# A hybrid decoder step: how x is loaded and transposed ahead of the first projection

### Which function is being tuned?

```python
D_MODEL = 1024; SEQ = 512; DEC_BATCH = 8; DEC_SEQ = 8
...
x_ext = jnp.concatenate([shift_prev[l][:, None].astype(x.dtype), x], axis=1)
proj = jnp.einsum("btd,dc->btc", x_ext, w_cat)          # w_cat: 1024 x 2560
att_in = proj[:, 1:, :N_ATT_COLS]
rw_cur = proj[:, 1:, N_ATT_COLS:]
rw_prev = proj[:, :-1, N_ATT_COLS:]
rw = rw_cur + (rw_prev - rw_cur) * mu
...
att = window_attention_banded(q, k, v, sinks)           # prompt; sample: with its cache
rw_out, wkv_l, v_first = rwkv7_time_mix(rw, wkv_prev[l], v_first, wt, l)
mixed = jnp.concatenate([att.astype(x.dtype), rw_out.astype(x.dtype)], -1) @ wt["w_o"][l]
x = layer_norm(ALPHA * x + mixed, wt["ln1_g"][l], wt["ln1_b"][l])
ffn = routed_moe(x, wt["w_router"], wt["router_bias"], wt["w_gate"][l], wt["w_up"][l], wt["w_down"][l])
x = layer_norm(ALPHA * x + ffn, wt["ln2_g"][l], wt["ln2_b"][l])
```

### What does the change do?

The five x tiles get a staging buffer each (two beyond the weight ring's six buffers, three in the area of later temporaries), and ScalarE issues all five loads at once. The transposes of tiles 0, 2 and 4 go to banks 3 and 4, those of tiles 1 and 3 to banks 5 and 6. TensorE transposes tiles 0 and 1, issues the first half of projection tile 0, transposes tiles 2 to 4, and then issues the second half. SyncE loads the identity alone ahead of the first weight tile, and the parameters after it; it loads weight tile 1 after tile 1's transposes, and tiles 2 and 3, the router and the LoRA weights after the transposes of all five tiles. Semaphore counts follow.

```diff
--- before.py
+++ after.py
@@ -200,7 +200,7 @@
         mixA = v3(o_mixa, 4, NT)
         ring = v4(o_ring, RING, KT, P)
 
-        xst = [v2(o_ring + n * D, D) for n in (6, 7, 5, 4)]
+        xst = [v2(o_ring + 6 * D, D), v2(o_ring + 7 * D, D)] + [v2(o_temp + n * D, D) for n in range(3)]
         R4, K4, V4, A4, B4, SG4, G4 = (v3(o_rwkv + n * 4 * NT, 4, NT) for n in range(7))
         WA, GL = A4[:, 0, :], A4[:, 1, :]
         u = o_u
@@ -399,6 +399,8 @@
         def hsum_bank(n):
             return bank_of["hsum", n] if n < 6 else 6
 
+        X_LOAD = ("ld_rows0", "ld_rows1", "ld_rows2", "ld_rows3", "ld_bulk")
+
         def par_rows(p):
             return slice(64 * p, 64 * p + 64)
 
@@ -432,8 +434,7 @@
 
         @block.sync
         def _(sp):
-            sp.dma_start(ident, i_["consts"][:, 0:P]).then_inc(sem("ld_first"), 16)
-            sp.dma_start(par, i_["params"][:, :]).then_inc(sem("ld_first"), 16)
+            sp.dma_start(ident, i_["consts"][:, 0:P]).then_inc(sem("ld_ident"), 16)
 
             def load_win(ct):
                 if ct >= RING:
@@ -442,17 +443,19 @@
                   .then_inc(sem(f"win{ct % RING}"), 16)
 
             load_win(0)
+            sp.dma_start(par, i_["params"][:, :]).then_inc(sem("ld_const"), 16)
+            sp.wait_ge(sem("xt_ps"), 4)
             load_win(1)
-            sp.wait_ge(sem("xt_ps"), 4)
+            sp.wait_ge(sem("xt_ps"), 10)
             load_win(2)
             load_win(3)
-            sp.wait_ge(sem("xt_ps"), 8)
             sp.dma_start(wr, i_["w_router"].rearrange("(k p) e -> p k e", p=P)).then_inc(sem("ld_lora"), 16)
             sp.dma_start(LW[0:64, :], i_["decay_w2"][0]).then_inc(sem("ld_lora"), 16)
             sp.dma_start(LW[64:128, :], i_["aaa_a2"][0]).then_inc(sem("ld_lora"), 16)
             sp.dma_start(GW, i_["gate_g2"][0]).then_inc(sem("ld_lora"), 16)
             load_win(4)
             load_win(5)
+            sp.wait_ge(sem("ld_const"), 16)
             sp.dma_start(v2(o_const + P, NCONST - P), i_["consts"][:, P:NCONST]).then_inc(sem("ld_const"), 16)
             sp.dma_start(kc, i_["cache_k"][0].rearrange("b w h d -> w b (h d)")).then_inc(sem("ld_bulk"), 16)
             sp.dma_start(vc, i_["cache_v"][0].rearrange("b w h d -> w b (h d)")).then_inc(sem("ld_bulk"), 16)
@@ -588,7 +591,7 @@
                     sp.dma_start(o_["y_rows"][i * P:i * P + r, :], x1b[0:r, i, :]).then_inc(sem("out"), 16)
                 sp.wait_ge(sem("out"), 16 * (2 + 3 + 5))
             sp.wait_ge(sem("out"), 16 * (2 + 3))
-            sp.wait_ge(sem("ld_rows0"), 112)
+            sp.wait_ge(sem("ld_rows0"), 96)
             sp.wait_ge(sem("ld_rows1"), 64)
             sp.wait_ge(sem("late_out"), 16 * TILES2)
 
@@ -640,7 +643,7 @@
 
                 r = trows(i)
                 if i >= 3:
-                    pool.wait_ge(sem(f"ld_rows{i - 3}"), (112, 64)[i - 3])
+                    pool.wait_ge(sem(f"ld_rows{i - 3}"), (96, 64)[i - 3])
                 pool.dma_start(XB[i % 3][0:r], x1d[i * P:i * P + r, :]).then_inc(sem(f"yab{i % 3}"), 16)
                 for n, dst in ((0, YA), (1, YB)):
                     pool.indirect_dma_start(out=dst[i % 3][0:r], out_offset=None, in_=ysd[:, :],
@@ -728,27 +731,32 @@
         def _(pe):
             mm = pe.matmul
 
-            def transpose_x():
-                for n in range(10):
-                    i, h = n // 2, n % 2
-                    rows = P if i < 4 else 72
-                    if h == 0:
-                        pe.wait_ge(sem(f"ld_rows{i % 4}"), 16 * (i // 4 + 1))
-                    if n == 0:
-                        pe.wait_ge(sem("ld_first"), 32)
-                    if n >= 2:
-                        pe.wait_ge(sem(("xt_act", "xt_dve")[n % 2]), n // 2)
+            def transpose_x(i):
+                rows = P if i < 4 else 72
+                pe.wait_ge(sem(X_LOAD[i]), 16)
+                if i == 0:
+                    pe.wait_ge(sem("ld_ident"), 16)
+                for h in range(2):
+                    if i >= 2:
+                        pe.wait_ge(sem(("xt_act", "xt_dve")[h]), i - 1)
                     for k in range(4):
                         c = (4 * h + k) * P
-                        ins = pe.transpose(ps[:, 5 + n % 2, k * P:k * P + rows], xst[i % 4][0:rows, c:c + P],
+                        ins = pe.transpose(ps[:, 3 + 2 * (i % 2) + h, k * P:k * P + rows], xst[i][0:rows, c:c + P],
                                            ident[0:rows, 0:rows])
                     ins.then_inc(sem("xt_ps"), 1)
-                pe.wait_ge(sem("xt_act"), 5)
-                pe.wait_ge(sem("xt_dve"), 5)
 
             def project(ct):
+                if ct == 0:
+                    transpose_x(0)
+                    transpose_x(1)
                 pe.wait_ge(sem(f"win{ct % RING}"), 16 * (ct // RING + 1))
                 for part, lo, n in (("first", 0, HALF), ("second", HALF, HALF + 72)):
+                    if ct == 0 and part == "second":
+                        for i in range(2, 5):
+                            transpose_x(i)
+                    if ct == 0:
+                        pe.wait_ge(sem("xt_act"), 2 if part == "first" else 5)
+                        pe.wait_ge(sem("xt_dve"), 2 if part == "first" else 5)
                     wait_read(pe, (part, ct))
                     for k in range(KT):
                         ins = mm(ps[:, bank_of[part, ct], 0:n], ring[:, ct % RING, k, :], xT[:, k, lo:lo + n],
@@ -784,7 +792,7 @@
                 pe.transpose(ps[0:NS, 6, 0:P], vT[:, NP_:NT], ident)
                 pe.transpose(ps[:, 6, P:2 * P], kT[:, 4 * P:5 * P], ident)
                 pe.transpose(ps[0:NS, 6, 2 * P:3 * P], kTs, ident).then_inc(sem("kv_ps"), 1)
-                pe.wait_ge(sem("ld_bulk"), 32)
+                pe.wait_ge(sem("ld_bulk"), 48)
                 for h in range(2):
                     pe.wait_ge(sem("kv_tok"), h + 1)
                     for b in range(4):
@@ -849,7 +857,7 @@
 
                 if n == 0:
                     pe.wait_ge(sem("lora_evac"), 12)
-                    pe.wait_ge(sem("ld_const"), 16)
+                    pe.wait_ge(sem("ld_const"), 32)
                 else:
                     pe.wait_ge(sem(("bonus_read", "norm_read")[n % 2]), (n + 1) // 2)
                 pe.wait_ge(sem(("hsum_in_a", "hsum_in_b")[n % 2]), n // 2 + 1)
@@ -861,7 +869,6 @@
                 mm(ps[:, hsum_bank(n), 0:NS], C("blk"), s[:, NP_:NT], start=True, stop=True) \
                     .then_inc(sem("hsum_ps"), 1)
 
-            transpose_x()
             for ct in range(COLT):
                 if 2 <= ct < 8:
                     lora(2 * (ct - 2))
@@ -1151,7 +1158,7 @@
 
                 r = trows(i)
                 if i == 0 and 0 in ks:
-                    pe.wait_ge(sem("ld_bulk"), 48)
+                    pe.wait_ge(sem("ld_bulk"), 64)
                     pe.wait_ge(sem("y_ev"), 2)
                 if i == 1 and 0 in ks:
                     pe.wait_ge(sem("so_ev"), NB + 1)
@@ -1365,17 +1372,13 @@
             T = Tally(act)
             A = act.activation
             for i in range(5):
-                if i == 4:
-                    act.wait_ge(sem("xt_ps"), 2)
-                for t in (range(4) if i == 0 else (4, ) if i == 4 else ()):
-                    src = i_["x_prompt"][0, t * P:(t + 1) * P, :] if t < 4 else i_["xs9"][:, :]
-                    act.dma_start(xst[t % 4][0:src.shape[0], :], src).then_inc(sem(f"ld_rows{t % 4}"), 16)
-                if i >= 1:
-                    for n in ((2 * (i - 1), ) if i < 4 else (6, 8)):
-                        act.wait_ge(sem("xt_ps"), n + 1)
-                        r = 72 if n == 8 else P
-                        T.up(A(xT[:, 0:4, (n // 2) * P:(n // 2) * P + r],
-                               ps[:, 5, :].rearrange("p (k c) -> p k c", c=P)[:, :, 0:r], ACT.Copy), "xt_act")
+                src = i_["x_prompt"][0, i * P:(i + 1) * P, :] if i < 4 else i_["xs9"][:, :]
+                act.dma_start(xst[i][0:src.shape[0], :], src).then_inc(sem(X_LOAD[i]), 16)
+            for i in range(5):
+                act.wait_ge(sem("xt_ps"), 2 * i + 1)
+                r = 72 if i == 4 else P
+                T.up(A(xT[:, 0:4, i * P:i * P + r],
+                       ps[:, 3 + 2 * (i % 2), :].rearrange("p (k c) -> p k c", c=P)[:, :, 0:r], ACT.Copy), "xt_act")
 
             def scale_mix(ct):
                 m = mix_index(ct)
@@ -1384,6 +1387,7 @@
                     act.wait_ge(sem("mixed"), 2 * (m - 1))
                 else:
                     act.wait_ge(sem("zeroed"), 3)
+                    act.wait_ge(sem("ld_const"), 16)
                 mu = par[:, MU + m:MU + m + 1]
                 T.up(A(mixtmp[:, m % 2, 1:1 + HALF], ps[:, bank_of["first", ct], 0:HALF], ACT.Copy, scale=mu), "mix_scaled")
                 act.wait_ge(sem("proj"), 2 * ct + 2)
@@ -1691,13 +1695,13 @@
             T.up(dve.memset(mixtmp[:, :, 0:1], 0.0), "zeroed")
             T.up(dve.memset(kT[:, 0:P], 0.0), "zeroed")
```

(16 more changed lines are left out.)

### What does the profiler show before the change?

The page is one execution under the profiler, slowest core; times in us unless marked ns, Lnnn a source line. Parts: engine busy times, 40 slices in busy tenths (PEclk is TensorE's granted clock), DMA queues, the critical chain, the costliest instruction groups (busy, mean ns, idle before and its releaser), DMA issues.

```text
span 880.0 us, 15637 instructions
## 1 busy us (share of the span) xinstructions
PE 774.0 (88%) x6843; PEld 474.5 (54%) x6843; DVE 365.5 (42%) x684; ACT 181.5 (21%) x396; POOL 69.9 (8%) x84
## 2 busy tenths in 40 slices
PE   4999999999999789987899971999999999999830
PEld 3767776657689679974644541444334433443210
DVE  1100257878644765635774458300000000000976
ACT  1222135354232222241310010111111111111200
POOL 0040000000000000004150001000000000103230
PEclk8999999999979999999999975999999999999975
DMA  9484111000070000000049711799889999999872
GB/s 310 142 306 171 58 49 48 25 1 1 1 230 4 2 16 4 4 3 1 1 147 411 294 36 48 265 430 363 330 339 425 426 418 340 424 404 389 339 244 120
DMA packets 36314, 166.52 MB, mean 189 GB/s; under 512 B 13572, under 2 KB 16132, under 8 KB 29844
## 3 DMA queue, kind: packets, MB, share of 16 engines
q1 hardware_dynamic: 26432, 130.33, 38.7%
q0 software_dynamic: 7280, 25.96, 8.1%
q10 hardware_dynamic: 2532, 9.21, 2.6%
HBM read 143.65 MB, written 21.87 MB: 188 GB/s over the span
## 4 chain that ended last, share of the span: by engine, by line
PE 75%; DVE 11%; DMA 6%; ACT 3%; issue 3%; POOL 1%; POOLq 0%; ACTq 0%; SPq 0%; DVEq 0%
PE ps L1285 18%; PE ps L754 16%; PE ps L1308 9%; PE ps L1165 7%; PE ps L963 2%; PE ps L947 2%; DMA arena<-expert_rows,smalli 2%; PE ps L981 2%; PE ps L935 1%; PE ps L1271 1%; PE ps L801 1%; DVE arena L1797 1%; DMA expert_rows<-arena 1%; PE ps L910 1%; PE ps L773 1%
## 5 line engine op out<-in xcount | busy, mean ns | idle before, releaser
L1285 PE MATMUL ps<-arena 128*32 128x512 f32 (+2 forms) x800 | 183.1, 595 | 1.9 <-issue 1.0
L754 PE MATMUL ps<-arena 128*128 128x256 f32 (+1 forms) x640 | 163.8, 414 | 0.6 <-ACT arena L1377 0.6
L754 PEld LDWEIGHTS ps<-arena 128*128 128x128 f32 x640 | 120.9, 191 | 35.6 <-ACT arena L1377 0.8
L1285 PEld LDWEIGHTS ps<-arena 128*32 128x32 f32 (+2 forms) x800 | 67.8, 139 | 108.2 <-issue 106.9
L1308 PE MATMUL ps<-arena 128*32 128x512 f32 (+2 forms) x400 | 93.3, 602 | 6.2 <-ACT arena L1627 6.2
L2188 DVE TENSOR_TENSOR arena<-arena,ps 128x512 f32<-128x512 f32 x13 | 8.9, 687 | 159.4 <-PE ps L1285 159.4
L1308 PEld LDWEIGHTS ps<-arena 128*32 128x32 f32 (+2 forms) x400 | 33.5, 140 | 57.3 <-issue 50.9
L1165 PE MATMUL ps<-arena 128*128 128x512 f32 (+1 forms) x160 | 62.9, 594 | 0.0
L1165 PEld LDWEIGHTS ps<-arena 128*128 128x128 f32 (+1 forms) x160 | 26.0, 178 | 33.0 <-issue 32.4
L2194 DVE COPY arena<-ps 128x512 f32<-128x512 f32 x13 | 9.0, 690 | 64.0 <-PE ps L1308 64.0
L632 POOL DMA_INDIRECT arena<-x_rows,smalli x13 | 12.3, 948 | 289.7 <-PE ps L1271 206.5
(11 more groups left out here) (350 smaller groups left out, 1030.0 us busy)
## 6 DMA issues: line engine op xcount, KB each, us to landing
arena<-in_w_gate SPq DMA_DIRECT2D x16, 2048.0 KB, 10.6
arena<-in_w_up SPq DMA_DIRECT2D x16, 2048.0 KB, 13.5
arena<-in_w_down SPq DMA_DIRECT2D x16, 2048.0 KB, 17.4
arena<-in_win SPq DMA_DIRECT2D x20, 512.0 KB, 3.6
expert_rows<-arena POOLq DMA_DIRECT2D x15, 512.0 KB, 11.9
expert_rows<-arena ACTq DMA_DIRECT2D x10, 512.0 KB, 10.0
arena<-in_wo SPq DMA_DIRECT2D x1, 4096.0 KB, 12.6
arena<-in_x_prompt ACTq DMA_DIRECT2D x4, 512.0 KB, 7.4
```

Source lines behind the costliest of these rows:

```text
L754: ins = mm(ps[:, bank_of[part, ct], 0:n], ring[:, ct % RING, k, :], xT[:, k, lo:lo + n], start=k == 0, stop=k == KT - 1)
L1285: ins = mm(ps[lo:hi, bank, :], xgT[b % 2][:, k, lo:hi], W[place(nm, x)][:, k, :], start=k == 0, stop=k == KT - 1)
```

### What were the times without the change?

| what | before |
|---|---|
| time, median of 3 runs | 879.77 us (879.76 to 886.33) |
| span of the profiled execution | 880.0 us |
| TensorE busy | 774.0 us (88%) |
| VectorE busy | 365.5 us (42%) |
| ScalarE busy | 181.5 us (21%) |
| mean granted TensorE clock | 0.950 |
| chain that ended last | PE 75%, DVE 11%, DMA 6%, ACT 3% |
| L754, projection matmuls | 640, 163.8 us busy |

### Did it help?

The kernel now needs 0.54% less time.

The changed kernel takes 877.07 us (median of 20 runs, 875.09 to 881.35) beside 881.16 us for the kernel before (20 runs). The ratio is 0.9946, with a 95% interval of 0.9931 to 0.9961: about 0.5% faster, where 872.0 us had been forecast. The medians differ by 4.09 us. The forecast was counted from 879.77 us, the median of the 3 runs known then. The profiled execution took 877.14 us, and its span is 875.3 us (before 880.0).

The account below looks back on a forecast made before the run. The head was taken to be bound by x's transposes, the late fifth tile and the half clock; 10.0, 13.6, 17.3 and 21.7 us for successive steps, against 29.4 before, gave 7.7 us less: 872.0 us, range 869.8 to 875.5.

Parts of the forecast that it names:

- X tiles 0 and 1 transposed by 9.2 us: Head: two tiles at 232 ns a transpose, 3.7 us from about 5.4 us; 0.8 us for last eviction and signal gives 10.0.
- The first half, 3.4 us: Projection tile 0, first half: about 3.4 us at full clock plus 0.2 us for a clock not yet up, reaching 13.6 us.
- the half clock behind the old gap: First projection half before the change: granted clock 0.50 after more than 4 us without a matmul, counted as the gap's cost.
- X tiles 2 to 4 transposed and evicted in 3.7 us: Between the projection halves: three tiles at 136 ns a transpose with the eviction behind them, 3.7 us, reaching 17.3 us.
- four PSUM banks add little over two: x transposes at the head: four banks add little, since with two they already ran nearly without gaps; no size given.
- The second half, 4.4 us: Projection tile 0, second half: 4.4 us, done at 21.7 us instead of 29.4, so 7.7 us less.
- The loads shouldn't bind: x loads at the head: five tiles need about 11 us to land, the third is wanted at 13.6 us.
- The late weight tiles and LoRA weights: Weights requested near 16.5 us; landing after 29.5 us would halve the clock, losing about 10 us: 883 us. Slower by over 1%: 0.04.
- A gain at the head should reach the end nearly whole: Behind the head: TensorE's waits from 60 to 212 us add up to only 3.7 us, so little gain is lost.

Follow-up runs that it names:

- Early load alone: The kernel before with only the fifth x tile given its own buffer and loaded at once, cache loads after the last transpose: 881.49 us, ratio 0.9987.
- fillers ahead of the first tile: The changed kernel plus matmuls computing nothing of the output: five before x tile 0, two between tiles 0 and 1, two behind tile 1: 877.44 us, ratio 0.9938.

### Why was the prediction wrong: a half clock in the first projection half?

**The measured outcome.** The change makes the kernel 0.5% faster (877.07 us beside 881.16) because TensorE no longer stands idle for 4.67 us waiting for the late sample rows at 17.34 us. Projection tile 0 is done 5.61 us earlier, at 23.87 instead of 29.48 us, and 4.7 us of that reach the end of the profiled execution. Its first half starts 8.94 us earlier (10.22 against 19.16 us); 2.99 us of that go to the transposes of x tiles 2 to 4, which now stand between its halves, and 0.34 us to slightly longer halves. The first half itself is no faster: 5.97 us against 5.90, mostly at the half clock in both kernels.

What brings the gain is the early load of the fifth tile, together with the other parts that let the transposes run on. In the kernel before ScalarE requested that load at 10.30 us, behind its evictions of three tiles, though the transposes of the first tile, whose buffer it takes, had ended by 7.6 us. Early load alone had projection tile 0 done 3.64 us earlier. With the new load order and four banks as well, but all transposes ahead of the projection, it was 6.94 us earlier. With the first projection half between the transposes, as in the changed kernel, it was 1.33 us less (22.54 against 23.87 us), with one more pause (0.88 us) and a later rise of the clock. These are single executions of each, and the whole times of these last two don't differ (0.9945 and 0.9946 of the time before).

**The direction was right, the size wrong.** The forecast took projection tile 0 to be done at 21.7 us, 7.7 us earlier, and all of that to reach the end: 872.0 us, with 875.5 us as the upper bound. Of the 5.1 us between 872.0 and the measured 877.07, 1.4 us are no step of the argument: the forecast was counted from 879.77 us, the median of 3 runs, and 20 runs of the kernel before gave 881.16. About 2.1 us were missed at the head (7.7 against 5.61), and about 1.5 us behind it (5.61 at the head, 4.09 between the medians). Step by step:

- X tiles 0 and 1 transposed by 9.2 us and the first half started at 10.0 us: measured 9.34 and 10.22 us. The times are right, partly by luck. The forecast had the sixteen transposes in one run from 5.4 us; they began at 4.74 us and then stood 0.66 us waiting for tile 1's load, and the two cancel.
- The first half, 3.4 us and "0.2 us for a clock not yet up": measured 5.97 us. This is the step that failed: the clock was not nearly up but at half speed for most of that half, and the term was 2.4 us too small, more than the whole miss at the head (2.1 us). The forecast also counted the half clock behind the old gap as a cost that would go; it stayed, 5.97 us where it had been 5.90. I had taken the clock to be up, since in the kernel before the transposes came to full speed at about 9.9 us. There they ran nearly without a pause from 5.64 us on. In the changed kernel they start 0.9 us earlier, but x tile 1 lands only at 7.37 us, so TensorE pauses for 0.66 us, and for 0.88 us again before the first half. Its matmuls then take 634 ns until about 14.8 us, and 377 ns behind that. With the two pauses filled by transposes that compute nothing, and nothing else changed, the first half took 3.69 us and projection tile 0 was done at 21.40 us; with the second pause alone filled 4.13 us and 22.24 us. With fillers ahead of the first tile as well it was 3.69 us and 21.21 us.
- X tiles 2 to 4 transposed and evicted in 3.7 us: measured 2.99 us, 0.7 us in the change's favour. The claim that four PSUM banks add little over two was wrong as well. With the transposes in two banks and nothing else changed this stretch took 4.22 us. The claim was read from transposes at half speed, where four of them take about 0.9 us and hide an eviction of 0.6 or 0.7 us; at full speed four take about 0.45 us and don't.
- The second half, 4.4 us: measured 4.69 us.
- The loads shouldn't bind: right for x tiles 2 to 4, none of which was waited for, and wrong for tile 1, whose load held TensorE for 0.66 us. With that pause kept and the one behind it filled, the first half took 4.13 us, against 3.69 us with both filled.
- The late weight tiles and LoRA weights, as the way to a slower kernel: they were requested at 18 to 21.7 us, and the LoRA matmuls (31.63 us) and projection tile 2 behind them followed without a wait. It didn't happen. (Its price was added up wrongly: 872.0 and about 10 us are 882 us, not 883.)
- "A gain at the head should reach the end nearly whole": right as far as the first expert matmul, where the lead was 5.8 us; then 1.2 us were lost in two gathers that took 17.94 and 6.63 us instead of 17.25 and 6.09. The other profiled kernels had 17.12 to 17.75 and 6.20 to 6.89 us there, in no order that follows the head, so this need not belong to the change.

The first eight transposes of the changed kernel take 1.97 us, and eight at full speed in the kernel before 1.09 us. The Trainium skill, "TensorE: Matmul & The Clock Gate", Part 1, says that the throttled clock is the default and that activity releases it. By that rule the head's first work is slow, and the traces agree: in all eight traces of this case the first matmuls or transposes run at half speed.

From 12 to 13 us the granted clock stands at 1.00, while each matmul takes 634 ns and later 377 to 380 ns. The same page, under "Seeing it yourself", warns that the clock events in a trace can't be trusted blindly. No event was found wrong here: there was none yet at 12 us, and the view shows 1.00 for that.

**What stays open.** At the head the accounts agree to within some 0.6 us, the whole time doesn't. Where projection tile 0 was done 2.66 us earlier than in the changed kernel (fillers ahead of the first tile), the ratio to before was 0.9938 against 0.9946, with intervals of about 0.2% each way. With the early load alone it was 3.64 us earlier than before and the ratio was 0.9987 (0.9962 to 1.0011). From the start of the state stage (the RWKV-7 mixing) to the output projection, which the head doesn't touch, the profiled executions took between 184.1 and 188.2 us, so a head gain of this size can drown there. What makes this spread was not tried. The clock alone doesn't order it: its mean there was 0.96 in the two longest (188.2 and 187.7 us), but also 0.96 in the changed kernel (185.7 us), and 0.98 in the kernel before (185.8 us).

The moment of the clock's rise was not looked at in more than one execution of each kernel. In the eight traces the rise comes at 6.5 to 9.9 us where TensorE had no pause of 0.6 us or more ahead of it, at 11.3 and 13.1 us with one, and at 14.8 and 16.3 us with two. The order is clear, and two of these runs were foretold; but within the kernels with one pause it differs by 1.8 us, and with two by 1.5 us, so the share of one pause isn't settled.

### What carries over to other kernels?

When a change breaks the first TensorE work of a kernel into pieces with short waits between them, price the next matmuls at the half clock too, and look whether the work between the waits could run on: with all transposes first the first projection tile was done 1.33 us sooner than with the interleaving here, though the whole time was the same. Take a transpose's or matmul's price from rows at the clock that it will have, as that also decides whether evictions hide behind it. Look where in its engine's stream a load is requested: this one stood behind three evictions that it didn't need. And look at what else is loading when a load is moved forward: beside weight tiles 1 to 3, and with only the fifth tile's load moved forward, the fourth x tile landed at 12.23 us and TensorE had waited 1.46 us for it; with those weight tiles held back and all transposes first, no transpose waited behind 7.77 us.

### What was unexpected of the hardware?

- Ahead of its first change of level the granted clock is shown as 1.00 though the matmuls run at half speed (634 ns against 377 to 380 ns for a matmul entry of 256 columns). At a kernel's start the durations are the witness, not that column.
- With two pauses of 0.66 and 0.88 us in TensorE's first work the half clock lasted until 14.8 us in this execution, and until 16.3 us in that of the kernel with two banks and the same pauses; with both filled, full speed came at 8.7 us.
- Transposes alone bring the full clock: in the kernel before it came at 9.9 us, when TensorE had done nothing but transposes.
- With the fifth tile's load alone moved forward, a pause of 1.46 us behind a short spell at full clock was followed by a mean granted clock of 0.52 from 12.2 to 19.0 us. In the kernel before, a pause of 0.58 us at nearly the same place was followed by eight transposes in 1.09 us, at full speed.
